# A hybrid attention and pooling step on eight cores: key scale rows laid out in full, state copies packed into fewer jobs, statistics and pooling sums moved

## The chip, the cores and the metric

The kernel runs on all 8 cores of one Trainium2 chip, one launch, no traffic between the cores. The metric is the device time of the slowest core in microseconds (us). All times of the trace are counted from the start of a core's span. A lower time is better.

## The reference

One layer of a decoder: 2048 prompt tokens and 8 single sample tokens, width 1024, all in float32.

```python
h = rms_norm(x, norm_g) * (1 + scale) + shift          # scale, shift, gate = silu(c) @ w_ada + b_ada
q, k, v, z_a, u_b, z_b, g_a, g_b = split(h @ w_in)     # 3 groups x 4 heads x 128 for q, k and v
k = rms_norm(k, k_gain)                                # per head; q likewise
a = dilated window attention, (window, dilation) = (128,1), (512,4), (2048,16), groups merged by softmax mass
p = (trailing means of u_b over 2, 4, 8, 16 positions - u_b) @ w_pool, bias, scale
y = x + gate * ((sigmoid(g_a) * ((a * silu(z_a)) @ w_a_out) + sigmoid(g_b) * ((p * silu(z_b)) @ w_b_out)) @ w_out)
```

It also returns the new key, value and pooling states. For the sample tokens these are the old states moved up by one row with the new row at the end. The kernel makes that move as plain copies from memory to memory: 31 of them, 11.0 MB on each core.

## The kernel before

**Tiling.** A core owns half of the prompt (1024 tokens) and one of four residue classes in it, so 256 queries, plus one sample token. It needs keys and values of 1152 tokens for group 0 (nine tiles of 128), and 512 tokens of its class for the others. Every product is made from three passes over split operands (high times high, low times high, high times low: lines 1271 to 1273), eight k-steps of three matmuls, 24 matmuls in all. ScalarE (ACT) makes the high part `wH` of a weight chunk (`weights_hi`, line 679) and VectorE (DVE) the low part `wL` (`weights_lo`, line 915).

**Jobs.** `plan()` writes out 128 jobs, one product each, and every engine's program runs over the same list `for n in range(len(JOBS))`; other steps hang on job numbers. Jobs 0 to 26 are keys and values of group 0, in three pieces of three tiles: K half 0, K half 1, V half 0 of piece 1 (0 to 8), then of piece 2 (9 to 17), then of piece 3 (18 to 26). Jobs 27 to 35 are V half 1. Then K (36 to 41) and V (42 to 47) of group 1, K (48 to 55) and V (56 to 63) of group 2, U (64 to 67), Q (68 to 79), gates and attention, outputs.

**What a job waits for.** TensorE (PE) starts job n when its weights are split and when the bank of job n - 3 has been read (`bank_read`). For a key job that reading is DVE's `key_norm` (line 963, into `kst`), which follows ACT's squares and root of that job; DVE runs it in its iteration n + 1. For a value job it is a copy by ACT. So DVE must come back to a key within two jobs; a value needs nothing of DVE.

**Weights.** A unit is a weight block; units 0 to 3 serve group 0, 4 to 7 group 1, 8 to 11 group 2. Six slots hold them, so unit u is loaded (line 404, 1024 KB) when an earlier unit's last job is done: unit 3 after job 20, 4 after 23, 5 after 26, 6 after 35, 7 after 38. Three jobs later (`SPLIT_LAG`) ACT and DVE split it, and for units 4 and up PE makes a small product from the raw weights ahead of that job's product (`small`, line 1319), so PE itself waits for the load.

**Normalisation.** The context is normalised in pieces 1 to 3 of 384 tokens and piece 4, the 256 history tokens of the class. `x_square` (ACT, line 651) and `x_sums` (DVE, lines 847 to 849) start at SQUARE_AT; `x_sum` (PE, line 1281) follows at SUM_AT, the root one job later, and the scaled high and low parts over the four jobs after that (PARTS_AT). Job 9 needs piece 2, job 18 piece 3, and group 1 (job 36) piece 4.

**Pooling sums.** From the normalised rows eight window steps make trailing means, one for each k-step. The first three are summed on GpSimd (POOL, lines 605 to 614) once piece 4 is there; for the other five DVE does it (`windows`, lines 996 to 1005), then the means (1014) at MEAN_AT, ACT a high part two jobs later, DVE the low part three jobs later (line 1020). U (job 64) reads them all.

**The SP queue.** All loads and the state copies (`copy_piece`, line 470) are issued in order by SP; a copy at job n first waits until n jobs are done. COPY_FROM and COPY_TO spread the 31 copies evenly. The gate weights of adaLN (`V<-in_gada`, line 442, eight tiles of 512 KB, three buffers) are loaded at GATE_LOAD and used by PE at GATE_RUN (line 1304).

**Start.** Eight blocks `ada` (1024 KB, line 409, four buffers) give shift and scale: PE multiplies them (line 1289), DVE copies the rows, PE transposes (`modulation_T`), DVE adds (`modulation`). The first four blocks serve the k-steps 0 to 3 (half 0), the last four the k-steps 4 to 7 (half 1). Jobs 0 to 2 are computed in two halves of k-steps for that reason: `product(n, range(KH))` with KH = 4, then the rest interleaved.

Of the kernel before, what the change touches and what calls it, by code (L numbers as in the profile page):

```python
# [28 lines left out]
P = 128  # L29
D = 1024  # L30
KT = D // P
# [119 lines left out]
def build(nc, t):  # L151
    whole = ExitStack()
    with whole:
# [165 lines left out]
        last_of = lambda kind: jobs_of(kind)[-1]  # L319

        V0_LAST = max(j["n"] for j in JOBS if j["kind"] == "V" and j["g"] == 0)
        MEAN_AT = [V0_LAST + 1 + i for i in (0, 1, 1, 4, 8, 12, 16, 20)]
        PRE_ORDER = tuple(range(PRE))
        POOL_WINDOWS = PRE_ORDER
        POOL_LOWS = ()
# [3 lines left out]
        PIECE_AT = [min(j["n"] for j in JOBS if j["kind"] == "K" and j["g"] == 0 and j["tile"] == p * PTILES) for p in range(PIECES)]  # L329
        THIRD_AT = 2  # L330
        SQUARE_AT = (1, 9, 18)
        SUM_AT = (3, 11, 20)
        ROOT_AT = tuple(n + 1 for n in SUM_AT)
        PARTS_AT = {at + 1 + i: (p + 1, (2 * i, 2 * i + 1)) for p, at in enumerate(ROOT_AT) for i in range(KT // 2)}
        GATE_LOAD = {3: range(GATE_BUFS), 8: range(GATE_BUFS, 2 * GATE_BUFS), 11: range(2 * GATE_BUFS, KT)}
        GATE_RUN = {7: range(GATE_BUFS), 10: range(GATE_BUFS, 2 * GATE_BUFS), 13: range(2 * GATE_BUFS, KT)}
        GATE_BIAS = 16
        GATE_OVER = min(n for n in jobs_of("V") if JOBS[n]["tile"] == TILES0 - 6)

# [58 lines left out]
        with nc.Block() as block:  # L398
            @block.sync
            def _(sp):  # L400
                def load(n):

                    u = UNITS[n]
                    sp.dma_start(slot_of(w_raw, n), t["ws"][u["chunk"]:u["chunk"] + u["chunks"]].rearrange("a p x -> p a x")).then_inc(w_landed[u["slot"]], 16)
# [22 lines left out]
                load(0)  # L427
                for k in range(ADA_BUFS, 2 * ADA_BUFS):
                    load_ada(k)
                sp.dma_start(gains[:, :, :].rearrange("p g e -> p (g e)"), t["k_gain"].to_broadcast([P, GROUPS * E])).then_inc(gains_in, 16)  # L430
                sp.dma_start(gain_rows[:, :], t["gain_rows"]).then_inc(gains_in, 16)
                load(1)
                load_x(1)
                load(2)
                load_x(2)
# [33 lines left out]
                    g, a, b = pieces[i]  # L469
                    sp.dma_start(t[f"skv{g}"][a:b], t[f"state{g}"][a + 1:b + 1]).then_inc(copied, 16)  # L470

                COPY_FROM, COPY_TO = 5, V0_LAST + 7
                copies = 0
                for n in range(len(JOBS)):
                    for u in [u for u in range(len(UNITS)) if UNITS[u]["after"] == n]:
# [148 lines left out]
            def _(act):  # L624
# [28 lines left out]
                def x_root(p):  # L653

                    n = AT[p][1]
                    act.wait_ge(sum_done, p + 1)
                    if p:
                        act.wait_ge(h_scaled, p * KT)
                    nc.scalar.activation(rsx[:, 0:n], bank(7)[:, 0:n], ACT.Sqrt, bias=roots[:, 0:1], scale=1.0 / D).then_inc(x_ms, 1)
# [16 lines left out]
                def weights_hi(n):  # L676
                    u = UNITS[n]
                    act.wait_ge(w_landed[u["slot"]], landed_count[n])
                    nc.scalar.activation(slot_of(wH, n), slot_of(w_raw, n), ACT.Copy).then_inc(w_hi, 1)  # L679
# [3 lines left out]
                nc.scalar.activation(scT[:, :, 0:2], c_in[:, :, :], ACT.Silu).then_inc(sc_ready, 1)  # L683
                x_square(0)
                x_root(0)
                weights_hi(0)
                first_highs(0)
                first_highs(1)
                weights_hi(1)
                for n in range(len(JOBS)):  # L690
# [143 lines left out]
            def _(dve):  # L834
# [335 lines left out]
                modulation_rows(0)  # L1170
                first_normed(0)
                modulation(0)
                weights_lo(0)
                first_parts(0)
                first_normed(1)
                modulation_rows(1)
                modulation(1)
                first_parts(1)
# [85 lines left out]
            def _(pe):  # L1264
# [243 lines left out]
                pe.wait_ge(made_const, 2)  # L1508
                pe.wait_ge(sc_ready, 1)
                for i in range(ADA_BUFS):  # L1510
                    if i == 2:
                        x_sum(0)
                    ada(i)
                pe.wait_ge(const_in, 16)
                modulation_T(0)

                ada(ADA_BUFS)
                ada(ADA_BUFS + 1)
                product(0, range(KH))
                ada(ADA_BUFS + 2)  # L1520
                ada(ADA_BUFS + 3)
                product(1, range(KH // 2))
                modulation_T(1)
                product(1, range(KH // 2, KH))
                product(2, range(KH))
                for k in range(KH, KT):
                    for n in range(PTILES):
# [48 lines left out]

INPUTS = {
    "xc": (P, KT, CTX), "xh": (P, KT, HISTORY), "xo": (P, KT, CW), "cT": (P, KT, 2), "const": (P, NCONST), "mask": (P, 2, KEYS),
    "vec": (P, 40 + GROUPS), "k_gain": (1, GROUPS * E), "gain_rows": (NROWS // 2, 2 * E), "ada": (2 * KT // ADA_ROWS, P, ADA_ROWS, D), "gada": (KT, P, D),
    "ws": (NCH, P, CHUNK), "wpool": (P, 4, P), "pstate": (NPS, HE),  # L1580
    "state0": (128, 2, HE), "state1": (512, 2, HE), "state2": (2048, 2, HE),
}
# [37 lines left out]
def arrange(x_prompt, x_sample, state_kv_w128, state_kv_w512, state_kv_w2048, state_pool, c_prompt, c_sample, norm_g, w_ada, b_ada, w_in, q_gain, k_gain,  # L1620
# [24 lines left out]
    for core in range(CORES):  # L1645
        half, c = divmod(core, CLASSES)
        t0 = half * SPAN
        ctx = np.zeros((CTX, D), np.float32)
        first = t0 + c - P
        ctx[max(-first, 0):TOKENS] = x[max(first, 0):first + TOKENS]  # L1650
        ctx[SAMPLE] = xs[core]
        hist = x[c:SPAN:CLASSES] if half else np.zeros((HISTORY, D), np.float32)
        mine = np.concatenate([x[t0 + c:t0 + SPAN:CLASSES], np.repeat(xs[core:core + 1], CW - OWN, 0)])
        const, mask = constants(half, c)
        cores.append(dict(
            xc=up(ctx), xh=up(hist), xo=up(mine), cT=up(np.concatenate([c_prompt, c_sample[core:core + 1]])),
            const=const, mask=mask, vec=vec, k_gain=k_gain[0].reshape(1, -1), gain_rows=gain_rows, ada=ada, gada=gada, ws=ws, wpool=wpool,
            pstate=state_pool[0, core], state0=state_kv_w128[0, core].reshape(128, 2, HE), state1=state_kv_w512[0, core].reshape(512, 2, HE),
            state2=state_kv_w2048[0, core].reshape(2048, 2, HE)))
    return [{f"in_{k}": np.ascontiguousarray(a, dtype=np.float32) for k, a in core.items()} for core in cores]  # L1660
# [34 lines left out]
```

## Time and profile before

| | us |
|---|---|
| runs of the kernel, median (lowest, highest) of 3 | 503.45 (503.05, 505.0) |
| the profiled execution's own time | 506.93 |
| its span, slowest core (3) | 505.1 |
| its spans, all cores | 494.5 to 505.1 |

| engine | busy us | share of the span |
|---|---|---|
| PE | 454.2 | 90% |
| PE weight load | 414.7 | 82% |
| DVE | 297.4 | 59% |
| ACT | 221.4 | 44% |
| POOL | 35.9 | 7% |

The page counts the matrix engine as busy while a matmul is in its pipeline. It also gives the clock that TensorE was granted (PEclk, as a share of full speed) and the mean busy share of the 16 DMA engines with the bytes that they moved; a copy from memory to memory is counted once in these bytes, though memory is read and written. The trace's views give single waits, instructions in order of time, and sums over chosen stretches. HBM read over the span was 78.58 MB and written 16.87 MB.

### The profile page before, as it was taken

To read this page: it belongs to the slowest core of one execution; us is meant where nothing else is said; L and a number is where in the kernel's file an instruction comes from. 1 tells how busy PE (TensorE), PEld (TensorE's weight loads), DVE (VectorE), ACT (ScalarE), POOL (GpSimd) and SP (SyncE) were. 2 spreads that over 40 slices of the span, in tenths; PEclk is the share of its full clock that TensorE was granted. 3 is DMA by queue.
4 is the path that set the end of the run, shared out by engine and by line. 5 is a ranking of instruction groups with operands and counts; after the bars stand their busy time and mean duration, and the time that the engine had idled before them with its cause. 6 is when DMAs were issued, how large, how long until landed. Compare 5 with 4: busy or idle time off the path is not lost.

```text
span 505.1 us, 9344 instructions; the slowest of 8 cores (494.5 to 505.1 us)
## 1 busy us (share of the span) xinstructions
PE 454.2 (90%) x3817; PEld 414.7 (82%) x3817; DVE 297.4 (59%) x558; ACT 221.4 (44%) x447; POOL 35.9 (7%) x69
## 2 busy tenths in 40 slices
PE   0647699997988989898989999999999999999997
PEld 0226699997877977787888999999888888899997
DVE  0564793847731179479982155555566466768942
ACT  3133664543542147234543263446664444564430
POOL 0000000063079100000000000000000000000000
PEclk9959899998999999799999999999999999999999
DMA  7999949525765267031454466685542352247541
GB/s 223 323 339 262 324 138 219 163 83 140 159 162 133 84 204 252 17 129 71 143 173 145 150 187 242 203 283 165 170 125 85 126 167 105 85 127 249 192 143 42
DMA packets 28794, 85.03 MB, mean 168 GB/s; under 512 B 3328, under 2 KB 13368, under 8 KB 26976
## 3 DMA queue, kind: packets, MB, share of 16 engines
q1 hardware_dynamic: 23568, 79.72, 51.8%
q10 hardware_dynamic: 5184, 4.72, 2.7%
q8 instruction: 30, 0.49, 0.4%
q14 instruction: 12, 0.10, 0.1%
HBM read 78.58 MB, written 16.87 MB: 189 GB/s over the span
## 4 chain that ended last, share of the span: by engine, by line
PE 68%; DMA 15%; DVE 9%; ACT 4%; issue 2%; SPq 1%; ACTq 0%; DVEq 0%
PE ps L1271 19%; PE ps L1273 18%; PE ps L1272 17%; DMA ada_in<-in_ada 7%; DMA w_raw<-in_ws 7%; PE ps L1476 3%; DVE wL L915 2%; PE ps L1458 1%; PE ps L1319 1%; PE ps L1438 1%; DVE xsq L847 1%; ACT wH L679 1%; DVE means_raw L1014 1%; DMA out_kv<-kst 1%; ACT xsq L651 1%
## 5 line engine op out<-in xcount | busy, mean ns | idle before, releaser
L915 DVE TENSOR_TENSOR wL<-w_raw,wH 128x1024 fp32r<-128x1024 f32 (+1 forms) x68 | 95.8, 1413 | 59.4 <-ACT wH L679 59.2
L679 ACT ACTIVATE wH<-w_raw 128x1024 fp32r<-128x1024 f32 (+1 forms) x68 | 81.5, 1203 | 20.3 <-DMA w_raw<-in_ws 20.2
L1271 PE MATMUL ps<-wH,hH 128*128 128x256 f32 x288 | 85.8, 298 | 2.4 <-DVE kst L963 1.3
L1271 PE MATMUL ps<-clsH,wH 128*128 128x258 f32 x288 | 84.9, 295 | 0.0
L1272 PE MATMUL ps<-wH,hL 128*128 128x256 f32 x288 | 83.1, 289 | 0.0
L1273 PE MATMUL ps<-wL,hH 128*128 128x256 f32 x288 | 82.9, 288 | 0.0
L1273 PE MATMUL ps<-clsL,wH 128*128 128x258 f32 x288 | 81.7, 284 | 0.0
L1272 PE MATMUL ps<-clsH,wL 128*128 128x258 f32 x288 | 81.5, 283 | 0.0
L1271 PE MATMUL ps<-wH,clsH 128*128 128x256 f32 x224 | 66.0, 295 | 5.0 <-DVE kst L963 5.0
L1272 PE MATMUL ps<-wH,clsL 128*128 128x256 f32 x224 | 63.9, 285 | 0.0
L1273 PE MATMUL ps<-wL,clsH 128*128 128x256 f32 x224 | 63.7, 284 | 0.0
L1271 PEld LDWEIGHTS ps<-wH,hH 128*128 128x128 f32 x288 | 56.3, 196 | 7.0 <-issue 6.7
L1272 PEld LDWEIGHTS ps<-wH,hL 128*128 128x128 f32 x288 | 56.3, 196 | 0.3
L1273 PEld LDWEIGHTS ps<-wL,hH 128*128 128x128 f32 x288 | 56.3, 196 | 0.0
L1271 PEld LDWEIGHTS ps<-clsH,wH 128*128 128x128 f32 x288 | 54.4, 189 | 1.9 <-issue 1.8
L1272 PEld LDWEIGHTS ps<-clsH,wL 128*128 128x128 f32 x288 | 54.5, 189 | 0.1
L1273 PEld LDWEIGHTS ps<-clsL,wH 128*128 128x128 f32 x288 | 54.6, 189 | 0.0
L1271 PEld LDWEIGHTS ps<-wH,clsH 128*128 128x128 f32 x224 | 43.2, 193 | 9.7 <-issue 6.3
L1273 PEld LDWEIGHTS ps<-wL,clsH 128*128 128x128 f32 x224 | 43.4, 194 | 0.0
L1272 PEld LDWEIGHTS ps<-wH,clsL 128*128 128x128 f32 x224 | 43.2, 193 | 0.0
L1289 PE MATMUL ps<-ada_in,scT 128*32 128x256 f32 x128 | 13.2, 552 | 24.0 <-DMA ada_in<-in_ada 24.0
L716 ACT ACTIVATE sq<-ps 128x128 f32<-128x128 f32 x64 | 17.0, 271 | 38.7 <-PE ps L1273 38.6
(222 smaller groups left out, 799.3 us busy)
## 6 DMA issues: line engine op xcount, KB each, us to landing
w_raw<-in_ws SPq DMA_DIRECT2D x56, 512.0 KB, 4.1
w_raw<-in_ws SPq DMA_DIRECT2D x12, 1024.0 KB, 6.7
ada_in<-in_ada SPq DMA_DIRECT2D x8, 1024.0 KB, 14.6
out_skv<-in_state SPq DMA_DIRECT2D x22, 340.0 KB, 5.9
x_raw<-in_xc SPq DMA_DIRECT2D x3, 1536.0 KB, 20.2
V<-in_gada SPq DMA_DIRECT2D x8, 512.0 KB, 7.2
out_kv<-kst ACTq DMA_DIRECT2D x22, 128.0 KB, 2.1
out_skv<-in_state SPq DMA_DIRECT2D x8, 344.0 KB, 6.7
```

What stands on the lines that cost most here:

```text
L651: nc.scalar.activation(xsq[:, :, 0:AT[p][1]], x_piece(p), ACT.Square).then_inc(xsq_ready, 1)
L679: nc.scalar.activation(slot_of(wH, n), slot_of(w_raw, n), ACT.Copy).then_inc(w_hi, 1)
L716: nc.scalar.activation(sq[:, i % 2, cols], bank(n % 3)[:, cols], ACT.Square, accum_out=kss[:, i % 3, hl:hl + 1]).then_inc(k_sq, 1)
L847: chained(nc.vector.tensor_tensor(xsq[:, 0:4, 0:n], xsq[:, 0:4, 0:n], xsq[:, 4:8, 0:n], ALU.add))
L915: nc.vector.tensor_tensor(slot_of(wL, n), slot_of(w_raw, n), f32(slot_of(wH, n)), ALU.subtract).then_inc(w_lo, 1)
L1014: done = nc.vector.scalar_tensor_tensor(means_raw[:, k, w * CW:w * CW + OWN], sums[w][:, 3:WIN], 1.0 / POOLS[w], at[:, 3:WIN, 3], ALU.mult ...
L1271: nc.tensor.matmul(out, sH, mvH, start=(i == 0), stop=False)
L1272: nc.tensor.matmul(out, sL, mvH, start=False, stop=False)
L1273: last = nc.tensor.matmul(out, sH, mvL, start=False, stop=(i == len(terms) - 1))
L1289: last = nc.tensor.matmul(bank(3 + half)[QUAD * j:QUAD * (j + 1), 0:2 * P], scT[:, k, :], ada_in[:, i % ADA_BUFS, k - k0, j * 2 * P:(j + 1 ...
L1319: last = nc.tensor.matmul(out, ts[:, k, :], weights(w_raw, n, k), start=(k < 4), stop=(k >= 4))
L1476: nc.tensor.matmul(out, PT[:, a, :], v, start=(a == 0), stop=False)
```

## The change

- MEAN_AT: the window steps 3 to 7 move from jobs 40, 44, 48, 52 and 56 to 43, 46, 52, 56 and 59.
- SUM_AT: PE's `x_sum` of piece 2 moves from after job 3 to after job 4, that of piece 4 from after job 20 to after job 22. Roots and parts move with them.
- Gate weights: the second load moves from job 8 to 7; the runs from 7, 10, 13 to 6, 10, 14.
- State copies: all 31 are issued at jobs 4 to 20, where it was 5 to 42.
- Start: `k_gain` comes as 128 full rows in memory, not as one row broadcast by the transfer, and the load of unit 1 goes ahead of it. ACT makes the first normalised high parts before the first weight high part, DVE the same for the low parts. PE makes `x_sum(0)` one block earlier, takes all four later `ada` blocks in a row, and only then the first halves of jobs 0 to 2.

```diff
-        MEAN_AT = [V0_LAST + 1 + i for i in (0, 1, 1, 4, 8, 12, 16, 20)]
+        MEAN_AT = [V0_LAST + 1 + i for i in (0, 1, 1, 7, 10, 16, 20, 23)]
...
-        SUM_AT = (3, 11, 20)
+        SUM_AT = (4, 11, 22)
...
-        GATE_LOAD = {3: range(GATE_BUFS), 8: range(GATE_BUFS, 2 * GATE_BUFS), 11: range(2 * GATE_BUFS, KT)}
-        GATE_RUN = {7: range(GATE_BUFS), 10: range(GATE_BUFS, 2 * GATE_BUFS), 13: range(2 * GATE_BUFS, KT)}
+        GATE_LOAD = {3: range(GATE_BUFS), 7: range(GATE_BUFS, 2 * GATE_BUFS), 11: range(2 * GATE_BUFS, KT)}
+        GATE_RUN = {6: range(GATE_BUFS), 10: range(GATE_BUFS, 2 * GATE_BUFS), 14: range(2 * GATE_BUFS, KT)}
...
-                sp.dma_start(gains[:, :, :].rearrange("p g e -> p (g e)"), t["k_gain"].to_broadcast([P, GROUPS * E])).then_inc(gains_in, 16)
+                load(1)
+                sp.dma_start(gains[:, :, :].rearrange("p g e -> p (g e)"), t["k_gain"]).then_inc(gains_in, 16)
                 sp.dma_start(gain_rows[:, :], t["gain_rows"]).then_inc(gains_in, 16)
-                load(1)
...
-                COPY_FROM, COPY_TO = 5, V0_LAST + 7
+                COPY_FROM, COPY_TO = 4, 20
...
+                first_highs(0)
                 weights_hi(0)
-                first_highs(0)
                 first_highs(1)
...
-                weights_lo(0)
                 first_parts(0)
                 first_normed(1)
+                weights_lo(0)
...
-                    if i == 2:
+                    if i == 1:
                         x_sum(0)
...
-                ada(ADA_BUFS)
-                ada(ADA_BUFS + 1)
-                product(0, range(KH))
-                ada(ADA_BUFS + 2)
-                ada(ADA_BUFS + 3)
-                product(1, range(KH // 2))
+                for i in range(ADA_BUFS, 2 * ADA_BUFS):
+                    ada(i)
+                product(0, range(KH // 2))
                 modulation_T(1)
-                product(1, range(KH // 2, KH))
+                product(0, range(KH // 2, KH))
+                product(1, range(KH))
                 product(2, range(KH))
...
-    "vec": (P, 40 + GROUPS), "k_gain": (1, GROUPS * E), ...
+    "vec": (P, 40 + GROUPS), "k_gain": (P, GROUPS * E), ...
...
-            ... k_gain=k_gain[0].reshape(1, -1), ...
+            ... k_gain=np.repeat(k_gain[0].reshape(1, -1), P, 0), ...
```

## Rows read from the trace of the kernel before

**Rows 1.** Span and mean granted clock of core 7.
```profile
core 7: 504.5 us, clock 0.972
```

**Rows 2.** PE's waits in core 3: engine, line, awaited, us in total, times, longest.
```profile
PE ps L1271 <- DVE kst L963: 6.3, 3, 3.1
PE ps L1281 <- DVE xsq L849: 5.8, 2, 3.1
PE ps L1319 <- DMA w_raw<-in_ws: 5.6, 3, 3.1
```

**Rows 3.** PE's waits in core 7.
```profile
PE ps L1271 <- DVE kst L963: 6.5, 4, 3.2
...
PE ps L1319 <- DMA w_raw<-in_ws: 2.9, 2, 2.6
```

**Rows 4.** Stretches of core 3: us, busy us per engine, PEclk, DMA share, GB/s.
```profile
26.00:39.40 13.40, 7.69 (x56) 4.36 (x60) 7.98 (x15) 4.31 (x5) 0.00 (x0) 0.51 0.99 308
60.10:63.40 3.30, 3.30 (x18) 3.30 (x18) 3.23 (x8) 0.00 (x1) 0.00 (x0) 0.54 1.01 276
121.60:124.80 3.20, 3.20 (x18) 3.20 (x17) 1.71 (x2) 0.00 (x0) 0.00 (x0) 0.53 1.04 185
```

**Rows 5.** The same view, one stretch of core 7.
```profile
197.00:212.00 15.00, 11.83 (x91) 10.31 (x89) 8.54 (x13) 4.95 (x8) 0.00 (x0) 0.89 0.29 109
```

**Rows 6.** PE in order of time, core 3: start, us, instruction, idle before.
```profile
35.51 0.58 PE L1271 MATMUL ps<-wH,hH 128*128 128x256 f32 x1
...
38.37 1.48 PE L1289 MATMUL ps<-ada_in,scT 128*32 128x256 f32 x16
41.46 1.07 PE L1289 MATMUL ps<-ada_in,scT 128*32 128x256 f32 x16 [1.61 <-DMA ada_in<-in_ada]
...
46.87 0.36 PE L1271 MATMUL ps<-wH,hH 128*128 128x256 f32 x1 [1.06 <-DVE hL L891]
```

**Rows 7.** Line 442, core 3, stretch 50 to 56.5: first three gate loads.
```profile
L442 SPq DMA_DIRECT2D V<-in_gada x3: 535/648/4592, 50.4 to 55.7; - x3
...
DMA to landing us min/median/max: 11.4/11.9/13.8
```

**Rows 8.** Stretches of core 3 with the DMA engines full.
```profile
50.00:60.00 10.00, 6.07 (x45) 5.38 (x44) 7.42 (x11) 8.55 (x24) 0.00 (x0) 0.99 1.01 336
75.00:93.00 18.00, 18.00 (x161) 16.85 (x160) 9.43 (x17) 8.15 (x26) 0.00 (x0) 1.00 0.94 227
```

**Rows 9.** DMA issues, core 3, 75 to 93: KB each, us to landing.
```profile
V<-in_gada SPq DMA_DIRECT2D x3, 512.0 KB, 7.2
out_skv<-in_state SPq DMA_DIRECT2D x3, 340.0 KB, 7.7
```

**Rows 10.** PE in order of time, core 3: the small products (L1319).
```profile
139.40 1.07 PE L1319 MATMUL ps<-w_raw,ts 128*32 128x256 f32 x16 [1.28 <-DMA w_raw<-in_ws]
...
153.13 1.07 PE L1319 MATMUL ps<-w_raw,ts 128*32 128x256 f32 x16 [3.07 <-DMA w_raw<-in_ws]
```

**Rows 11.** The chain of core 3, stretch 110 to 206: start, us, what.
```profile
131.44 7.91 DMA w_raw<-in_ws
...
175.16 6.86 DMA w_raw<-in_ws
```

**Rows 12.** DVE in order of time, core 7, at the end of job 35.
```profile
174.77 1.70 DVE L1014 SCALAR_TENSOR_TENSOR means_raw<-pre_rows 128x256 f32<-128x256 f32 x3 [16.73 <-PE ps L1273]
```

**Rows 13.** POOL in order of time, core 3, first and last window step.
```profile
141.50 2.43 POOL L605 TENSOR_TENSOR pre_rows<-hH,hL 128x1036 f32<-128x1036 f32 x1 [23.41 <-DVE clsL L867]
...
165.88 0.20 POOL L614 TENSOR_TENSOR pre_long<-pre_long,const 128x4 f32<-128x4 f32 x1
```

**Rows 14.** DVE in order of time, core 3: key scaling and pooling step.
```profile
60.83 0.61 DVE L963 SCALAR_TENSOR_TENSOR kst<-ps,krs,gains 128x128 f32<-128x128 f32 x2
...
191.47 1.23 DVE L996 TENSOR_TENSOR x_raw<-hH,hL 128x1036 f32<-128x1036 f32 x1
...
198.11 0.61 DVE L1014 SCALAR_TENSOR_TENSOR means_raw<-means_raw,x_raw 128x256 f32<-128x256 f32 x1
```

## What the change does to the time: a prediction made blind

> **What bounds the kernel now.** I read the page first: PE is busy for 90% of the span, and the chain that ended last is 68% PE, 15% DMA, 9% DVE. So the end is set by PE's row of jobs, and what a change is worth is what it takes from or adds to PE's waits. The spans came next: core 3 is the slowest with 505.1 us, core 7 stands at 504.5 [rows 1], and others end up to 10 us earlier. Then PE's waits. After the start, core 3 waits for three things: keys scaled by DVE, 6.3 us; the sums of squares, 5.8 us; raw weights, 5.6 us [rows 2]. Core 7 has 6.5 us for keys and 2.9 us for weights [rows 3]. The stretches show a second price: after the waits of about 3 us the granted clock is at its lower level of 1.2 GHz for some 3.3 us, 0.54 and 0.53 in the means [rows 4], and each costs about 0.46 x 3.3 = 1.5 us of PE's work; around 200 us core 7 loses (1 - 0.89) x 15 = 1.65 us that way [rows 5].
>
> The profiled execution took 506.93 us for a span of 505.1, 3.5 us over the median of 503.45. I work on its spans and carry the difference over to the median.
>
> **Pooling sums (MEAN_AT).** One DVE step runs from 191.47 through the four means, the last starting at 198.11 [rows 14]: 7.2 us. Before, steps 3, 4, 5 and 6 stand at jobs 40, 44, 48 and 52. Those at 40 and 48 stand in front of the scaling of keys 40 and 48, and jobs 43 and 51 wait for these. After, steps 3 and 4 run at 43 and 46 and 6 and 7 at 56 and 59, where DVE owes PE nothing. From the end of job 41, DVE has two steps (14.4), two low parts and two weight splits, 21 us of work, before key 48 is due nine jobs of 3.05 us later: fits. Step 5 goes to job 52, where step 6 stood with at most a short wait; key 52 is due three jobs and one small product, 10.8 us, after job 51, and DVE needs 1.3 + 7.2 + 0.8 = 9.3. Step 7 at 59 has its low part at 62, with job 64 reading it last of its eight k-steps. So the key waits go: of core 7's 6.5 us, 1.3 stand at 52 us and stay, 5.2 go, and the clock loss of 1.65 with them: **-6.85 us** on core 7. Bounds: -7.5, and -3 if step 5 still makes key 52 late.
>
> **State copies and the load of unit 3.** This is the part that I doubt. The copies before go out at 31 in 37 jobs; now 31 in 16, 1.94 per job of about 3.1 us. A copy is 340 KB [rows 9], 0.348 MB read and as much written, so the copies alone ask for 1.94 x 0.696 MB / 3.1 us, 435 GB/s of reads and writes, on each of the 8 cores, and the five later gate loads of 512 KB add some 45. What can a core get? With its DMA engines full and loads only, core 3 moved 336 GB/s [rows 8]. From 75 to 93 it moved 227 GB/s with a busy share of 0.94 [rows 8]: 4.09 MB, and five copies' writes of 0.35 make it 5.84 MB in 16.9 busy us, 345 GB/s. I take 355, a little over both, as queues ran dry here and there; the bounds are 310 and 400 GB/s.
>
> The Trainium skill (HBM Reference, Specifications (TRN2)) says that two cores share a stack of memory of about 716 GB/s, so each gets about 358 when both stream. The trace's 336 and 345 agree. By 358 the sum below would come out 0.7 us lower.
>
> So a queue builds up, and SP's queue is served in order: gates, copies, then weights. It starts when the last early load lands. The third gate tile was issued at 55.7 and took 11.9 us [rows 7]: 67.7. From there on, ahead of unit 3's load (SP issues it in front of the last copy): 30 copies of 0.696 / 0.355 = 1.96 us, 58.8; five gate tiles of 0.524 / 0.355 = 1.48, 7.4; the load itself 1.05 / 0.355 = 2.95. It lands at 67.7 + 58.8 + 7.4 + 3.0 = 136.8; job 20 ended at 117.2 before. ACT splits unit 3 in its iteration 23, ahead of the squares of key 23, and job 26 needs that key. Unit 4's load follows behind one copy: 136.8 + 1.96 + 2.95 = 141.7. PE's small product at job 26 needs it; before it began at 139.40 [rows 10], after a load of 7.91 us from 131.44 [rows 11]. (Key 23 comes at about 136.8 + 5.3, two splits and the scaling, no later than this.)
>
> From that small product to the end of job 35 core 3 took 175.16 - 139.40 = 35.76 us, 3.07 of it waiting for unit 5 [rows 10, 11]. Unit 5's load then meets no copies, so 32.7 are left, and 1.6 for the low clock after so long a wait: job 35 ends at 141.7 + 32.7 + 1.6 = 176.0. On core 7 it ended at 174.77 [rows 12]: **+1.2 us**, where without a queue the copies' removal would have given.
>
> **Sums of squares (SUM_AT).** Piece 2: x_sum waited 2.7 us at 58.57. Moved by a job it finds its data, but job 5 then needs key 2, which DVE has at 61.4 [rows 14], 1.8 us after x_sum would be done. 0.9 is saved, 1.5 more if the clock stays up. Piece 4: 3.1 us go, 0.4 come back as a wait of job 22 for key 19, and 1.5 of clock: -4.2 (core 7 -3.9). Both lie ahead of job 26, so with the queue above they only turn into a longer wait for unit 4: **0**. Piece 4's parts come later: POOL's three steps need 24.6 us, 141.50 to 166.08 [rows 13]. Behind the late splits they begin near 155 and end near 180, when DVE wants the third at job 37 (about 179): up to 1 us on DVE, hidden by two jobs of slack.
>
> **Gates.** The tiles 3 to 5 have four jobs to land, 12.4 us; behind four copies they need about 9. Tiles 6 and 7 land at 67.7 + 12 x 1.96 + 7.4 = 98.6, about when job 14 wants them; a wait up to 2 us falls ahead of job 26 too: 0.
>
> **Start.** The last `ada` block lands at 41.4 and is multiplied by 42.5; the second halves begin at 46.87 [rows 6], after a chain of DVE and ACT of 4.3 us. The first half of job 0, twelve matmuls from 35.51 to 38.37, was done while blocks were awaited. Now it comes after the last block, and PE idles there, where the clock was at 0.51 until 39.4 [rows 4]. The block's product then takes 1.9 for 1.07, and 36 matmuls follow: at 0.12 us each 4.3, at 0.24 (2.86 / 12) 8.6. Cost +0.8 to +5; I take +2.1. It is ahead of job 26 again: 0. The earlier x_sum(0) gains nothing, as DVE next waits for block 3. The gains transfer had 27 us until its first use, so the full rows and its place are worth 0, bounded by its issue of 0.64 us either way.
>
> **Sum.** Core 7: 504.5 + 1.2 - 6.85 = 498.9, now the slowest, since core 3 loses 1.3 more of waiting for weights and more clock. Against 505.1 that is -6.2, on the median 503.45 - 6.2 = **497.3 us**.
>
> **Rivals.** (a) No queue: written bytes cost little beside reads, or 400 GB/s and more are to be had. For: before, copies landed singly with the engines idle most of the time. Against: the 345 above. Then unit 4 is in time and all terms count on core 7: +2.1 start, -1.6 piece 2, -3.9 piece 4, -2.9 weights, -6.85 pooling, so -13.1: 491.4, which is 13.7 under 505.1, and 489.7 on the median.
>
> (b) Slower: the same queue at 310 GB/s. A copy is 2.25 us, a gate 1.69, a load 3.4: unit 3 lands at 67.7 + 67.4 + 8.5 + 3.4 = 147.0, unit 4 at 152.6, job 35 ends at 186.9, 12.1 later than before. 504.5 + 12.1 - 6.85 = 509.8: +4.7, 508.1 on the median. The change turns into a loss below some 332 GB/s. For: reads and writes mixed may do worse than reads alone, and unit 5's load took long beside copies.
>
> (c) The waits for keys only move, to jobs 51 to 56: -3 instead of -6.85, with the queue as forecast: -2.3, 501.1, about no change. For: only 1.3 us of slack at key 52.
>
> **Numbers.** Forecast 0.42, own range 493 to 501; (a) 0.28; (b) 0.18; (c) 0.12. A measurement of this kernel tells about 0.5%, 2.5 us, from no change. Faster: 0.38 of the forecast, 0.28 of (a) and 0.02 of (c), 0.68. Same: 0.04, 0.02 of (b) and 0.08 of (c), 0.14. Slower: 0.16 of (b) and 0.02 of (c), 0.18. The range goes from below (a) to almost (b): 487 to 507.
>
> **What would show it.** Rightly forecast: PE's waits for keys after 175 us gone; the wait for the sums of squares at piece 4 under 1 us; one long wait of the small product of job 26, or of job 26 for key 23, 4 to 9 us, with unit 3's load taking some 20 us from issue to landing; the DMA engines at 0.9 and more from 60 to 135. Wrong: unit 3's load landing within 10 us (then (a)), gate products waiting for their tiles by more than 2 us, or waits of PE for keys between jobs 48 and 56.

## The result: 514.3 us against 504.2, slower

| | before | after |
|---|---|---|
| median (lowest, highest), us | 504.23 (503.05, 505.42), 4 runs | 514.29 (512.95, 516.59), 4 runs |
| ratio, 95% interval | | 1.0192 [1.0162, 1.0222] |
| profiled execution's own time, us | 506.93 | 514.55 |
| its spans, us | 494.5 to 505.1 | 503.7 to 512.8 |

497.3 us was forecast, with a range of 487 to 507. The loss is of the kind of rival (b), the queue of copies at a lower rate, but larger: its forecast was 508.1. Some executions of every kernel end late, with the cores of one half of the chip at a lower granted clock; the ratios below leave these out as far as they were told apart, the medians do not, so the two can differ.

The page of the changed kernel, which shows its slowest core, 7: PE's busy time, the shares of the chain that ended last, and the DMA issues (KB each, median us from issue to landing).

```profile
PE 455.4 (89%) x3817; PEld 415.7 (81%) x3817; DVE 295.7 (58%) x558; ACT 221.2 (43%) x447; POOL 34.9 (7%) x69
...
PE 73%; DMA 19%; ACT 2%; DVE 2%; issue 1%; SPq 1%; ACTq 0%; DVEq 0%
...
w_raw<-in_ws SPq DMA_DIRECT2D x12, 1024.0 KB, 5.3
...
out_skv<-in_state SPq DMA_DIRECT2D x22, 340.0 KB, 18.1
...
V<-in_gada SPq DMA_DIRECT2D x8, 512.0 KB, 11.5
```

PE does the same work as before (455 us), and DMA's share of the chain rises from 15% to 19%. A state copy now lands 18.1 us after its issue, where it was 5.9 in the page of before (core 3): it stands in a queue. The gate tiles stand in it too (11.5 for 7.2). The middle weight load is no slower (5.3 for 6.7), as most of the twelve come when no copies are about.

PE's waits in core 7, the slowest (engine, line, awaited: us in total, times, longest):

```profile
PE ps L1271 <- DVE kst L963: 17.9, 3, 14.7
PE ps L1333 <- ACT rows L703: 3.6, 2, 2.5
PE ps L1304 <- DMA V<-in_gada: 3.3, 2, 1.8
...
PE ps L1281 <- DVE xsq L849: 1.0, 1, 1.0
```

Beside [rows 3], the 6.5 us for keys have become 17.9, but 14.7 of them are one wait. The wait for raw weights (2.9) is gone from the list. The chain of waits, the pieces around the two longest transfers (start, us, what):

```profile
83.45 17.15 DMA V<-in_gada
...
121.92 22.23 DMA w_raw<-in_ws
144.17 1.92 ACT wH L679
146.15 2.17 issue
148.78 0.35 DVE kst L963
149.27 0.55 PE ps L1271
```

Unit 3's load is issued at 121.92 and lands at 144.15. ACT then needs 1.9 us for its high part, and DVE, which the chain shows as "issue", 2.3 for the low part; only then does DVE scale a key, and PE goes on at 149.27. Two matmuls and one DVE step from the timelines of that core (start, us, what, idle time before it and what ended it):

```profile
149.27 0.55 PE L1271 MATMUL ps<-wH,hH 128*128 128x256 f32 x1 [14.70 <-DVE kst L963]
...
154.57 1.07 PE L1319 MATMUL ps<-w_raw,ts 128*32 128x256 f32 x16
```

```profile
187.01 1.15 DVE L1014 SCALAR_TENSOR_TENSOR means_raw<-pre_rows 128x256 f32<-128x256 f32 x2 [16.01 <-PE ps L1273]
```

Job 35 ended at 187.0, where before it ended at 174.77 [rows 12]: +12.2 us. From there to the end of the span it is 512.8 - 187.0 = 325.8 us, and was 504.5 - 174.8 = 329.7: -3.9. The two make the +8.3 of core 7.

Stretches of core 7 after (us, busy us per engine, PEclk, DMA share, GB/s):

```profile
66.00:121.00 55.00, 51.70 (x439) 48.09 (x439) 32.88 (x68) 26.32 (x80) 11.65 (x32) 0.94 0.96 185
...
134.00:149.00 15.00, 0.58 (x5) 0.34 (x4) 2.85 (x4) 2.99 (x7) 0.00 (x0) 0.59 0.81 210
149.00:154.00 5.00, 4.73 (x22) 4.76 (x23) 4.79 (x11) 1.71 (x5) 0.00 (x0) 0.51 0.10 32
```

and of core 7 before:

```profile
66.00:121.00 55.00, 52.20 (x463) 49.11 (x462) 36.68 (x73) 27.67 (x86) 12.95 (x34) 1.00 0.48 138
```

From 66 to 121 the DMA engines are busy for 0.96 of the time instead of 0.48: they bound the transfers of this stretch, while PE is still busy for 51.7 of its 55 us. From 134 to 149 PE stands still, and the job after runs with the clock at its lower level of 1.2 GHz (0.51). The transfers of 66 to 144 us in the changed kernel:

```profile
DMA packets 2295, 14.66 MB, mean 188 GB/s; under 512 B 609, under 2 KB 867, under 8 KB 1820
...
out_skv<-in_state SPq DMA_DIRECT2D x20, 340.0 KB, 18.5
...
V<-in_gada SPq DMA_DIRECT2D x5, 512.0 KB, 9.7
```

The 14.66 MB count a copy once. With the bytes of 30 copies a second time (10.4 MB) it is 25.1 MB in 78 us, 321 GB/s. The forecast used 355, rival (b) 310, and named 332 as the point where the change turns into a loss. Counted as in the forecast (only the 30 copies, five gate tiles and the load, 24.55 MB in 78.1 us) it is 314. The Trainium skill (HBM Reference, Specifications (TRN2)) gives about 358 GB/s for each of two streaming cores; the trace does not agree for this mixture, it shows 321 with the engines busy.

### The profile page after: what moved, and what is told of

It reads as the page before. It is cut to its first block, busy times and chain, and to the rows that moved or that the text cites. A ratio compares the mean times of both kernels' runs of the same rounds, so it can differ in the third digit from the quotient of the medians.

```text
span 512.8 us, 9345 instructions; the slowest of 8 cores (503.7 to 512.8 us)
## 1 busy us (share of the span) xinstructions
PE 455.4 (89%) x3817; PEld 415.7 (81%) x3817; DVE 295.7 (58%) x558; ACT 221.2 (43%) x447; POOL 34.9 (7%) x69
## 4 chain that ended last, share of the span: by engine, by line
PE 73%; DMA 19%; ACT 2%; DVE 2%; issue 1%; SPq 1%; ACTq 0%; DVEq 0%
PE ps L1271 21%; PE ps L1273 19%; PE ps L1272 19%; DMA w_raw<-in_ws 8%; DMA ada_in<-in_ada 7%; DMA V<-in_gada 3%; PE ps L1476 3%; PE ps L1319 2%; PE ps L1458 1%; PE ps L1438 1%; DMA out_kv<-kst 1%; PE ps L1384 1%; PE ps L1329 1%; PE ps L1304 1%; PE ps L1396 1%
## 5 line engine op out<-in xcount | busy, mean ns | idle before, releaser
L1271 PE MATMUL ps<-wH,hH 128*128 128x256 f32 x288 | 85.7, 298 | 17.9 <-DVE kst L963 17.9
L716 ACT ACTIVATE sq<-ps 128x128 f32<-128x128 f32 x64 | 17.0, 272 | 39.2 <-PE ps L1273 39.1
## 6 DMA issues: line engine op xcount, KB each, us to landing
w_raw<-in_ws SPq DMA_DIRECT2D x56, 512.0 KB, 4.1
out_skv<-in_state SPq DMA_DIRECT2D x22, 340.0 KB, 18.1
V<-in_gada SPq DMA_DIRECT2D x8, 512.0 KB, 11.5
```

Of the source, the lines that this page charges most:

```text
L716: nc.scalar.activation(sq[:, i % 2, cols], bank(n % 3)[:, cols], ACT.Square, accum_out=kss[:, i % 3, hl:hl + 1]).then_inc(k_sq, 1)
L1271: nc.tensor.matmul(out, sH, mvH, start=(i == 0), stop=False)
```

## The experiments

Before is run beside each on the same chip; its median was 507.5, 512.0, 505.1 and 505.0 us in the four groups, so ratios are compared, not times.

### One part at a time

**Copies alone** on the kernel before:
```diff
-                COPY_FROM, COPY_TO = 5, V0_LAST + 7
+                COPY_FROM, COPY_TO = 4, 20
```


> The kernel before with one edit: the state copies go out at jobs 4 to 20. Theory Q (a queue of copies in memory bandwidth, of some 340 GB/s read and written per core, ends ahead of unit 3's load): unit 3's load takes over 20 us from issue to landing, PE has one wait of 10 us or more at job 26 for key 23, gate tiles are awaited too, and more so with the shorter lead that they have here. The end comes 12 to 18 us later than before, 516 to 522 us. Rival S (the loss comes from the start, where 36 matmuls now run after the last block at the low clock, and from the moved sums): this kernel stays within 3 us of before.


Measured: 525.1 us, ratio 1.0331 [1.0285, 1.0378], so +17.6 us; on the 504.2 of the first comparison that ratio is 521 us. PE's waits in its slowest core:

```profile
PE ps L1271 <- DVE kst L963: 18.8, 5, 11.8
PE ps L1281 <- DVE xsq L849: 5.6, 2, 3.2
PE ps L1304 <- DMA V<-in_gada: 5.5, 4, 1.8
```

The long wait for a key is there without any other part of the change. The copies cause the loss.

**All but the copies** (the changed kernel with the two numbers of before):


> The changed kernel with one edit undone: the copies go out at jobs 5 to 42 again. Q: no wait of over 3 us left after the start; the pooling and the sums of squares give what they were sized at, together 10 to 12 us on the slowest core, the start costs some 2, waits for weights at jobs 26, 29 and 38 stay at 0 to 3 us each. 493 to 498 us. S: 510 us and more.


Measured: 501.05 us, 0.9828 [0.9744, 0.9913]. The other parts together gain 6.4 us by the medians and 8.7 by the ratio. In its slowest core PE waits 5.9 us for raw weights and 2.9 for keys; after the start no wait is over 1.9. Ratio by ratio, 1.033 and 0.983 add up to 1.016, near the 1.019 of the whole.

**Pooling sums alone:**
```diff
-        MEAN_AT = [V0_LAST + 1 + i for i in (0, 1, 1, 4, 8, 12, 16, 20)]
+        MEAN_AT = [V0_LAST + 1 + i for i in (0, 1, 1, 7, 10, 16, 20, 23)]
```


> The kernel before with one edit: the pooling sums at the jobs of the change. If the waits for keys 40 and 48 go and nothing takes their place: 5.2 us of waiting and 1.65 us of clock, 497 to 499 us. If the waits of PE for the rows at job 58 grow by 1 to 2 us, as in the changed kernel (2.5 for 1.3 us), and a low clock follows there: 500 to 501 us. Rival: the keys at jobs 52 to 55 are late instead, no change.


Measured: 500.68 us, 0.9844 [0.9796, 0.9893], -6.8 us by the medians and -7.9 by the ratio. Of the waits for keys 1.4 us are left. This term of the forecast (-6.85) stands.

**Start alone** (the changed order of the first steps and the full rows of `k_gain`, all else as before):


> The kernel before with the start of the change alone: order of the first blocks, splits and halves, full scale rows, unit 1's load ahead of them. Cold-start theory: the clock rises 5 us later (44 to 47 instead of 39 us), 12 more matmuls follow the last block, and jobs 0 to 2 end 1 to 3 us later; nothing behind absorbs it: +1 to +3 us, 505 to 507 us. Rival: the chain of DVE and ACT behind the last block hides it, within 0.5 us of before.


Measured: 509.39 us, 1.003 [1.0004, 1.0056], +1.9 us by the medians and +1.5 by the ratio. The stretches of its core 3:

```profile
30.00:46.00 16.00, 11.37 (x84) 6.07 (x85) 7.56 (x14) 3.34 (x5) 0.00 (x0) 0.53 0.97 334
46.00:60.00 14.00, 10.60 (x83) 10.14 (x81) 10.78 (x19) 11.34 (x27) 0.00 (x0) 0.88 0.99 311
...
50.00:66.00 16.00, 12.60 (x90) 11.80 (x89) 12.72 (x20) 9.84 (x30) 0.00 (x0) 0.82 0.90 297
```

The mean clock is 0.53 over the stretch in which the last four `ada` blocks are awaited, where core 3 of the kernel with the pooling sums alone, with the start of before on the same chip, has 0.75, and 0.88 in the next, where that has 0.95. Behind the 0.88 is a third level, 0.81, which stands from 50 to 65 us (the last line) and which no core shows there in the kernels of the same chip with the start of before. So the 1.5 to 1.9 us may come from this level as well as from the order of the blocks; the runs do not separate the two.

**Sums of squares alone:**
```diff
-        SUM_AT = (3, 11, 20)
+        SUM_AT = (4, 11, 22)
```


> The kernel before with SUM_AT alone changed to 4, 11, 22. Sized before: 0.9 us of waiting at piece 2 (a wait of 1.8 for key 2 takes the place of 2.7) and 2.7 at piece 4, and the low clocks behind both, 1.5 each, if they go: 3.6 to 6.6 us less, 0.987 to 0.993. Rival: the wait at piece 2 only changes its name with the clock still falling, and the later parts of piece 4 make something else late: within 0.3% of before.


Measured: 509.36 us against 512.02, 0.993 [0.9873, 0.9986], -2.7 us by the medians and -3.6 by the ratio. The waits for `xsq` are gone, and the waits for keys are 8.5 us beside 6.3 and 6.5 in [rows 2, 3]: part of what goes comes back, as was worked out.

### Is it the order of the queue or the amount in it?

**The loads of units 3 to 5 issued by ACT**, so that they don't stand behind copies in SP's queue:
```diff
+                    for u in [u for u in (3, 4, 5) if UNITS[u]["after"] == n]:
+                        act.wait_ge(proj_done, n + 1)
+                        nc.scalar.dma_start(slot_of(w_raw, u), ...).then_inc(w_landed[UNITS[u]["slot"]], 16)
```


> The changed kernel, copies at jobs 4 to 20 as in it, but the loads of units 3, 4 and 5 are issued by ACT, on its own queue, when their jobs are done. Order theory (the load is late because it stands behind the queued copies in SP's queue): unit 3's load lands within 6 to 12 us of its issue, PE's wait of 14 us at job 26 goes, gate waits of 3 us stay: 15 us less than the changed kernel, 0.97 to 0.985 of before. Bandwidth theory (all memory traffic is late alike while copies are queued, whichever queue): the load still takes 18 us and more and the time is that of the changed kernel, 1.02 of before.


Measured: 529.58 us, 1.0386 [1.0245, 1.0527]. Unit 3's load in core 0, and what waited for it:

```profile
L784 ACTq DMA_DIRECT2D w_raw<-in_ws x1: 446/446/446, 124.6 to 124.6; - x1
...
  ACT wH L680: 16.2, 1
...
DMA to landing us min/median/max: 23.2/23.2/23.2
```

It takes 23.2 us although it stands first in its own queue, behind nine copies that SP had issued before it. So SP's order is not the cause. But the load is not simply served after them either. The packets by queue from 132 to 143 us (q1 is SP's, q10 ACT's):

```profile
q1 hardware_dynamic: 126, 1.46, 63.0%
q10 hardware_dynamic: 128, 0.52, 32.9%
```

In the first 7 us after its issue the load got next to nothing, and then its packets went among those of the copies. It landed 0.8 us after the last of these (147.79, 147.03). The time is not that of the changed kernel, as the bandwidth theory had it: the ratio is 0.019 above. Two differences are in the trace. ACT, waiting for unit 3, issues unit 4's load only at 150.3 (131.3 in the changed kernel), and PE waits 2.4 us for it; and the slowest core has a mean clock of 0.909, with the level of 0.81 in several stretches, where the changed kernel had 0.953 on another chip. What each is worth was not tested.

**Half of each copy** (the kernel leaves the other half of the state rows uncopied):
```diff
-                    sp.dma_start(t[f"skv{g}"][a:b], t[f"state{g}"][a + 1:b + 1]).then_inc(copied, 16)
+                    sp.dma_start(t[f"skv{g}"][a:(a + b) // 2], t[f"state{g}"][a + 1:(a + b) // 2 + 1]).then_inc(copied, 16)
```


> The changed kernel with the same 31 copies at jobs 4 to 20, each of half the rows (the other half of the state rows is left out). Amount theory (memory gives a core some 340 GB/s of reads and writes): demand falls from 480 to 260 GB/s, no queue, copies land in 3 to 6 us, no gate wait, unit 3's load lands in time, PE's wait at job 26 is under 2 us: 0.97 to 0.985 of before. Number theory (the 31 issues and their landings in order are what costs, not their bytes): waits of 10 us at job 26 stay, 1.01 to 1.02.


Measured: 503.09 us, 0.9857 [0.9681, 1.0034]. Waits of the slowest core:

```profile
PE ps L1271 <- DVE kst L963: 2.2, 2, 1.2
PE ps L1319 <- DMA w_raw<-in_ws: 2.1, 1, 2.1
```

Unit 3's load lands in 6.9 us, and there is no wait for gates. With as many copies in the same jobs and half their bytes the loss is gone (the interval ends at 1.0034, below the 1.0162 at which that of the changed kernel begins): it is the amount.

### How much per job is too much?

The changed kernel has 1.94 copies per job, before it was 0.84. **Copies at jobs 4 to 30** (1.19 per job):
```diff
-                COPY_FROM, COPY_TO = 4, 20
+                COPY_FROM, COPY_TO = 4, 30
```


> The changed kernel with its 31 state copies at jobs 4 to 30, 1.19 per job instead of 1.94, all else as changed. Theory (a queue at the memory, served at about 315 GB/s of reads and writes, and only the backlog that unit 3's load meets costs time): ahead of unit 3's load stand 18 copies and 5 gate tiles, 18 x 0.696 MB + 5 x 0.524 MB = 15.1 MB, 48 us from 66 us on, so the queue is empty at 114 us, before the load is issued near 118 to 122. Unit 3 lands within 8 us of its issue, no wait of TensorE for keys over 3 us before 175 us, unit 4 and 5 land in 5 to 8 us, and the time is that of the change without its copies, ratio 0.983 to 0.992 to the kernel before. Rival (cost grows in proportion to the copies' rate, as each copy slows all that runs beside it): the copies alone cost 17.6 us at 1.94 per job against 0.84 before, so 1.19 per job costs 0.32 of that, 5.6 us, on 0.983: ratio 0.994 or more, with the loss spread over many waits.


Measured: 513.64 us, 1.019 [1.0144, 1.0235]. The queue theory misses the time. Of the loads it has unit 3's about right: in core 6 it lands in 9.3 us, and PE's longest wait for a key is 1.9. But unit 5's takes 11.4 us (5 to 8 expected) and is PE's longest wait for raw weights, 4.9. And the cores are apart by something new. The stretch from 75 to 100 us, first of core 4 (span 511.9), then of core 6 (497.7):

```profile
75.00:100.00 25.00, 25.00 (x196) 23.54 (x195) 15.51 (x33) 12.51 (x39) 0.00 (x0) 0.81 0.91 202
75.00:100.00 25.00, 25.00 (x226) 23.09 (x226) 17.98 (x38) 14.21 (x46) 0.00 (x0) 1.00 1.00 223
```

Both are busy for all 25 us, and core 4 gets through 196 matmuls where core 6 does 226. Its granted clock is 0.81, neither of the two levels, for some 160 us; cores 0 to 5 all show it, cores 6 and 7 not. Those two end at 497.7 and 492.4. In the runs of the kernel before on that chip the slower of the two has a median of 501.0 and the faster 494.9, so at full clock the change is worth 0.993 to 0.995: as near to the 0.994 of the rival, a cost in proportion to the copies' rate, as to the 0.983 to 0.992 of the queue theory.

**The same with the start of before:**


> Pooling sums, sums of squares and gates moved, start of before, copies at jobs 4 to 30 (1.19 per job). The queue theory: no backlog when unit 3's load is issued, it lands in 5 to 9 us, and TensorE waits no longer than without the move (0.980) by more than 3 us. If the granted clock stays up, ratio 0.980 to 0.987. If TensorE without waits beside full DMA engines is what brought the clock to 0.81 in the kernel with the copies at 4 to 30, then most cores show that level here too for 60 us or more between 30 and 200 us, and the ratio is above 1.00; if that belonged to the changed start, or to chance, it is absent.


Measured: 500.93 us, 0.9924 [0.9897, 0.9951]. No core shows 0.81 in any stretch, and core 6, the slowest with 500.3 us, has a mean clock of 0.979. Its waits:

```profile
PE ps L1319 <- DMA w_raw<-in_ws: 6.1, 2, 4.4
PE ps L1271 <- DVE kst L963: 5.8, 5, 2.1
```

With the clock up, the queue theory had 0.980 to 0.987, and missed: 0.9924 is 0.0123 or 6.2 us above the same kernel with the copies at 5 to 42 (0.9801, below), where the rival had 5.6. Unit 5's load, issued at 140.4, and awaited by PE for 4.4 us, shows where part of it comes from:

```profile
DMA to landing us min/median/max: 10.9/10.9/10.9
```

In core 6 of the kernel with the copies at 5 to 42 it takes 6.8, and PE's two waits there are 2.3 and 3.2 us. So not only the backlog that unit 3's load meets costs time. An estimate from rows above: three jobs, 9.3 us, ask for 3 x 1.19 copies of 0.696 MB and one load of 1.05 MB while units 3 to 5 are loaded, 380 GB/s, above the 321 that were to be had; before job 20, without the loads, it is 267. With 0.84 copies per job it is 301. That fits a second, smaller queue from job 20 on, but no run separates it from a cost in proportion.

**Copies at 4 to 30 once more:**


> The changed kernel with copies at jobs 4 to 30 once more, beside the run without its start. If the clock level of 0.81 for 160 us follows from this kernel, it is there again on most cores and the ratio is 1.01 to 1.025; if it was chance, 0.983 to 0.992, since no load waits behind a backlog.


Measured: a median of 514.36 us. In five of six runs some cores are at a mean clock of 0.87 to 0.94 and end at 504 to 524 us, while the rest end at 490 to 499; the sixth run has none of it and takes 500.5, 0.991 of the 505.0 of before. So it is no accident of one chip. Three cores of the profiled execution:

```profile
core 3: 498.6 us, clock 0.968
core 4: 505.0 us, clock 0.920
core 5: 511.4 us, clock 0.929
```

**Copies at jobs 4 to 25** (1.48 per job):


> The changed kernel with its copies at jobs 4 to 25, 1.48 per job. By the service times seen in the changed kernel (a copy 2.0 us, a gate tile 2.4, the load 4.5): ahead of unit 3's load stand 23 copies and 5 gates, 58 us from 66 on, so it lands near 128.5, some 10 us after its issue; unit 4 lands near 142 and TensorE waits 4 to 7 us for it or for the keys behind; unit 5 costs up to 3 more. Ratio 0.990 to 1.000 if the granted clock stays up, and 1.02 or more with the level of 0.81 for most of the first 200 us. Rival (only a full backlog costs): waits as with copies at 4 to 30.


Measured: 513.64 us, 1.0157 [1.0122, 1.0191]. In core 2, at full clock and 501.2 us, unit 3's load is issued at 116.7:

```profile
DMA to landing us min/median/max: 15.3/15.3/15.3
```

and of PE's waits the largest is

```profile
PE ps L1271 <- DVE kst L963: 11.4, 4, 7.9
```

It lands at 132.1 (128.5 expected) and PE's longest wait is 7.9 us (4 to 7 expected): it lies between those at 4 to 30 and at 4 to 20 (1.9 and 14.7), and the service times were a little too kind. Cores 6 and 7 are at 0.81 once more. There unit 3's load lands in 8.5 and 5.0 us; a slower PE ends its jobs, and so asks for copies, more slowly.

### Is there a version better than both?

**Pooling sums and sums of squares, nothing else:**


> Only the pooling sums and the sums of squares moved; start, gates and copies of before. If the two parts add (7 us alone and 3 to 4 us alone): 10 to 11 us, ratio 0.978 to 0.981. If one DVE wait only hides another (weights w_raw waited for instead, as in the change without its copies, where TensorE waited 5.9 us for raw weights): 7 us, ratio 0.985 to 0.988.


Measured: 495.41 us against 505.11, **0.9794** [0.9756, 0.9832]. The two parts add.

**With the gates too** (the change without copies and start):


> The change without its copies and without its new start: pooling sums, sums of squares and gates moved. If the new start costs 1.5 to 2 us wherever it is (as alone, 1.003), this is 1.5 to 2 us faster than the change without its copies (0.983): ratio 0.979 to 0.981; against pooling and sums without the gates, equal within 1 us if the gates are worth nothing. If the start's loss is hidden by a later wait: 0.983.


Measured: 494.72 us, 0.9801 [0.9768, 0.9834]. The gates are worth nothing either way. Beside the 0.9828 of all but the copies, the new start costs some 1.4 us at the median, within what these intervals can tell.

**Copies out of the way of the loads**, on pooling and sums:
```diff
-                COPY_FROM, COPY_TO = 5, V0_LAST + 7
+                COPY_AT = list(range(5, 20)) + [60 + 4 * i for i in range(16)]
```


> Pooling sums and sums of squares moved, gates and start of before, copies one per job at jobs 5 to 19 and then none until job 60, from there one every 4 jobs to 120, so that no copy runs beside the loads of units 3 to 11. Theory: TensorE's waits for raw weights (some 3 to 6 us with copies beside the loads) go, the loads land in 5 us, and the kernel is 2 to 5 us faster than pooling and sums with the copies at jobs 5 to 42: ratio 0.970 to 0.980. Rival: the loads are bound by their issue and size alone, and the late copies meet the loads of the output stages instead: ratio as without the move, or 1 to 3 us more.


Measured: 498.02 us, 0.9846 [0.9817, 0.9875], slower than with the copies at 5 to 42. The same placement with the gates moved as well:


> Candidate: the kernel before with pooling, sums and gates of the change, the start of before, and the copies one a job at jobs 5 to 19 and then one every four jobs from 60 to 120, none in jobs 20 to 59 where the 1024 KB loads have three jobs to land. If the copies beside those loads make PE's waits for raw weights (2.6 to 5.6 us on the slow cores before): these go too, nothing is late behind job 60 as loads there are 512 KB: 0.965 to 0.975 of before. Rival: copies at jobs 60 to 120 make loads of 512 KB late, 0.98 to 1.0.


Measured: 506.83 us against 512.02, 0.9884 [0.9605, 1.0164], which decides nothing. Two stretches of the late kernel's slowest core,

```profile
130.00:190.00 60.00, 60.00 (x519) 54.83 (x518) 33.91 (x62) 27.09 (x69) 21.98 (x27) 1.00 0.25 87
...
400.00:480.00 80.00, 76.54 (x630) 72.12 (x629) 54.05 (x105) 38.96 (x53) 0.00 (x0) 0.98 0.55 177
```

and the same two with the copies at 5 to 42:

```profile
130.00:190.00 60.00, 55.55 (x468) 50.68 (x466) 28.94 (x50) 25.42 (x61) 21.31 (x27) 0.97 0.54 164
...
400.00:480.00 80.00, 78.90 (x667) 74.83 (x666) 57.29 (x115) 40.27 (x54) 0.00 (x0) 1.00 0.47 154
```

PE gains 4.5 us where units 4 to 6 land, as expected, and is busy 2.4 us less at the end, where the copies now meet the loads of the output stages (over the whole run the 512 KB loads take 4.5 us at the median, for 4.0). The two cores are not the same one, so these differences are rough; on cores 0, 4 and 6 of both runs PE gains 1.5 to 4.2 us in the first stretch and loses 1.3 to 2.4 in the second. The rival's size came, 1 to 3 us more: 2.6 by the medians. That the late copies cause it is likely, but these stretches do not add up to it.

## Why the prediction was wrong, step by step

**The account of core 7.** 498.9 us were forecast for it and 512.8 measured, 13.9 more. Unit 3's load landed 7.4 us late (144.15 for 136.8). From there to the end of job 35 it took 42.9 us for 39.2, 3.7 more. From there to the end it took 325.8 for 322.9, 2.9 more. The first is the rate, the second the job that the load holds up, the third the rest of the pooling term. With the landing alone corrected the core would have ended at 506.2, 1.1 us behind the slowest core of before: no change. The loss needed the other two as well. The last 3 us from 497.3 to 514.29 are those between spans and medians: the median of before lies 1.65 us under its profiled span, that of the changed kernel 1.5 above.

**The rate, where it failed first.** The step is "I take 355, a little over both, as queues ran dry here and there", in the part on the copies and the load of unit 3. The queue itself was forecast rightly: copies, five gate tiles and the load, from the last early load on. By landings of core 7 that queue starts at 66.05 (67.7 forecast) and unit 3 lands at 144.15 (136.8). The 78.1 us are 30 copies in 61.8, 2.06 each (1.96 forecast: +3.0); five gate tiles in 11.8, 2.37 each (1.48: +4.4); the load in 4.5 (2.95: +1.6). The start gives 1.65 back. So the copies alone ran near the assumed rate (338 GB/s); the tiles and the load among them got only 221 and 232 GB/s of their own bytes. The 355 rests on a row with loads alone (336) and on one stretch with copies (345), and was put above both without a row that showed more. The 345 is also misread: five copies were issued in that stretch, but only four landed in it, and the packets of copies in it are 1.48 MB. Then 4.09 + 1.48 MB in 16.9 us give 329. The break-even of 332 comes to 328 by the forecast's own terms (26.3 MB in 80.25 us), and the effect of 358 in place of 355 to 0.6 us, not 0.7. So both rows, 336 and 329, lay within 3% of the break-even and could not tell the sign, and rival (b) at 0.18 was too cheap. Copies alone, half copies and copies at 4 to 25 show the term from three sides.

**What the load holds up, where it failed next.** Forecast: job 26, for key 23 or for unit 4. It was one job earlier, at job 25, for key 22. DVE splits the low part of unit 3 ahead of scaling key 22, and job 25 needs key 22's bank. So PE stopped for 14.7 us before job 25, and that job ran at 1.2 GHz: 5.3 us from its first matmul to the next product, for 3.05. Unit 4 had landed by then (148.78) and the small product at 154.57 waited for nothing. Rival (b) put unit 3 at 147.0 and job 35's end at 186.9; it was 144.15 and 187.0: the landing 2.9 us earlier, the key one job earlier, and the two cancel. From the small product to the end of job 35 it took 32.4 us (32.7 forecast): the wait for unit 5 went as said.

**Pooling sums, -6.85 forecast.** The waits of PE for keys after 175 us are gone, and alone the part gives -6.8 to -7.9 us. In the changed kernel only 3.9 are left behind job 35: the waits for ACT's `rows` (L703) are 3.6 us, and a low clock stands around 266 to 270 us. Why these grew was not tested, so for 2.9 us of this term the cause stays open.

**Sums of squares, 0 with the queue.** The `xsq` wait is 1.0 us, at the mark (under 1). Without a queue the step is worth 2.5 to 3.6 us: 0.9844 with pooling alone becomes 0.9794 with the sums beside it, and the sums alone give 0.993. The forecast had 5.5 for it there.

**Gates, a wait of up to 2 us.** Two waits of 1.5 and 1.8 us, 3.3 together, at 98 and 100 us: the tiles landed at 98.15 and 100.60 (98.6 forecast). They are ahead of job 25's wait and cost nothing more.

**Start, +2.1 and hidden.** Alone it costs 1.5 to 1.9 us, but with 15 us at a clock of 0.81 in it, which the forecast did not have, so that the sizes agree may be luck. In the changed kernel it lies ahead of the long wait. What it does beside many copies was not foreseen either: that clock for 160 us, below.

**Rivals.** (a), no queue, falls with unit 3's 22.2 us. (c), the key waits moving to jobs 51 to 56, falls with pooling alone. Of the marks set, the DMA engines' share (0.96 from 66 to 121) and unit 3's load of "some 20 us" came as forecast; the wait, "4 to 9 us" there, was 14.7.

## What to carry to other kernels

A copy from memory to memory costs its bytes twice; before packing copies, divide (2 x copies + loads) by the time of a job, and where that comes near the rate that the trace shows with the engines full, take the lowest such rate and not one above it, because the next load pays for the whole backlog, on SP's queue as on ACT's. Do the division for the stretches with loads by themselves. When a forecast has a break-even inside the spread of the rows that it rests on, give the other side a chance to match. Moving DVE's and PE's own steps to jobs where no one waits is worth what the waits say (here 2%), while no placement of the copies tried here beat that of before.

## What the runs showed of the hardware

- A queue of its own gives a load no lead: alone in ACT's queue it took 23.2 us behind SP's copies, as in SP's own (22.2). From 7 us after its issue its packets went among those of the copies (128 beside 126 in 11 us), and with the engines full it still landed last.
- The clock of TensorE has a level of 0.81 of full speed beside 0.5 and 1.0. With the new start and copies at 4 to 30 or 4 to 25 it held for about 160 us on two to eight cores in 19 of 20 executions (in the profiled ones from about 50 to 210 us; core 4: 196 matmuls in 25 us for 226), always on pairs of neighbours, and made them some 10 us longer. In shorter pieces, mostly of 15 us, it stood in the kernels of the first two groups, whatever their edit (0.88 from 46 to 60 us above). With the copies at 4 to 30 and the start of before no core had it in the profiled execution, and the mean clocks of all nine runs are 0.97 and above; the changed kernel itself, where PE stops for 14.7 us, shows none. When it sets in goes with the new start: in the seven other profiled kernels that have this start, on four chips, it begins between 49 and 54 us on two to eight cores; in the nine with the start of before none shows it before 58 us. A PE without pauses beside full DMA engines does not bring it on by itself: the kernel with the old start was as unbroken from 75 to 100 us and kept 1.0. The cause stays open. The Trainium skill (TensorE: Matmul & The Clock Gate, Seeing it yourself) describes a limiter at 13/16 for all cores of a die, set off when a third core of it starts dense matmuls. The level agrees with these runs; its reach does not: all eight cores multiply in every kernel here, most at full clock, and in one profiled execution it took cores 4 and 5 of a die and left 6 and 7.
